# Four modulation steps and the decay arguments move within a two-block diffusion-transformer kernel

## The diff under test

1. The schedule of modulation steps is another. The attention of layer 0 keeps six of its ten products, behind steps 1, 3, 5, 7, 8 and 10; the attention of layer 1 has six as before, but other segments; segments 2 to 5 of the second block's modulation are computed in the SSD head loop, behind heads 3 to 6, with their loads behind that of z in the ring and ahead of those of `w_out_2`. The turn of (2, 1) is done at the start of the second block.
2. The differences of the SSD heads are made by VectorE (`head_args`, four instructions and a signal) in place of four ScalarE Relus; the rows come in pool D in place of A; ScalarE exponentiates in two instructions in place of one.
3. A level's product is merged by a masked multiply and an add, in place of one `copy_predicated`.

```diff
--- before.py
+++ after.py
@@ -97,10 +97,11 @@
 
 
     early = [((0, 0), None), ((0, 1), (0, 0)), (None, (0, 1))]
-    first = {0: ((0, 2), None), 1: ((0, 3), None), 2: ((0, 4), (0, 3)), 3: ((0, 5), (0, 4)), 5: ((1, 0), None), 6: ((1, 1), (1, 0)),
-             7: ((1, 2), (1, 1)), 8: ((1, 3), None), 9: ((1, 4), (1, 3)), 10: ((1, 5), None), 11: (None, (1, 4))}
-    second = {0: ((2, 0), None), 1: ((2, 1), (2, 0)), 2: ((2, 2), (2, 1)), 3: ((2, 3), None), 4: ((2, 4), (2, 3)), 5: ((2, 5), (2, 4))}
-    return early, {0: first, 1: second}
+    first = {1: ((0, 2), None), 3: ((0, 3), None), 5: ((0, 4), (0, 3)), 7: ((0, 5), (0, 4)),
+             8: ((1, 0), None), 10: ((1, 1), (1, 0)), 11: (None, (1, 1))}
+    second = {0: ((1, 2), None), 1: ((1, 3), None), 2: ((1, 4), (1, 3)), 3: ((1, 5), (1, 4)), 4: ((2, 0), None), 5: ((2, 1), (2, 0))}
+    last = {3: ((2, 2), None), 4: ((2, 3), None), 5: ((2, 4), (2, 3)), 6: ((2, 5), None), 7: (None, (2, 4))}
+    return early, {0: first, 1: second, 2: last}
 
 
 class Tally:
@@ -336,7 +337,6 @@
         cum_s = sb("ssd_prefix_sums", 514)
         spare = X[:, 2:4, :].rearrange("p t n -> p (t n)")
         dt_rows, a_rows = spare[:, 0:512], spare[:, 512:1024]
-        back_cols = small[:, 72:88]
         decays = spare[:, 1024:2048].rearrange("p (n t) -> p n t", n=4)
         cols = area(23048, 224)
         BT = area(23272, 2, P)
@@ -379,6 +379,8 @@
                  (lambda r: slot_view(r)[:, :, 272:304], big(w, B_LR, B_Z)))
             for c0 in (B_Q, B_V, B_R, B_Z):
                 load_cols(w, c0, c0 + 512)
+            for step in LATE_STEPS[2].values():
+                load_mod_step(*step)
             for n in range(2):
                 load_cols(A["w_out_2"][0], 512 * n, 512 * n + 512)
             for c0 in range(0, D_FF, 512):
@@ -392,6 +394,7 @@
 
         def pe_block2(pe, T, next_slot, release, turn, turn_streams, dense, broadcast_gate, mod_step):
             due = T.step
+            mod_step(None, (2, 1))
             pe.wait_ge(S("xn_ready"), due("xn_ready", 2 + TILES))
             turn_streams(xn, range(TILES))
             pe.wait_ge(S("hT_ready_dve"), due("hT_ready_dve", 4))
@@ -558,10 +561,10 @@
             def row_out(h):
 
                 for row in (h, 8 + h):
-                    pe.wait_ge(S("freeA"), due("freeA"))
-                    b = bank_of("A", T.n["freeA"])
+                    pe.wait_ge(S("freeD"), due("freeD"))
+                    b = bank_of("D", T.n["freeD"])
                     pe.matmul(b[:, 0:258], ident[0:16, row:row + 1].to_broadcast([16, P]), cum_s[0:16, 0:258],
-                              start=True, stop=True).then_inc(S("fullA"), 1)
+                              start=True, stop=True).then_inc(S("fullD"), 1)
 
             row_out(0)
             row_out(1)
@@ -596,6 +599,8 @@
                 mm.then_inc(S("fullA"), 1)
                 if h in (1, 2):
                     next(own)
+                if h in LATE_STEPS[2]:
+                    mod_step(*LATE_STEPS[2][h])
 
             broadcast_gate(2, 0, 1)
             pe.wait_ge(S("o_ready"), due("o_ready"))
@@ -853,23 +859,20 @@
                         dve.wait_ge(S("freeD"), due("freeD"))
                         continue
                     mask = C("twice") if l == 0 else C("levels", 7, P)[:, l - 1, :]
+                    mask = mask.unsqueeze(1).to_broadcast([P, 4, P])
                     src = b[:, :].rearrange("p (n i) -> p n i", n=4)
-                    dst = att[:, par, :].rearrange("p (n i) -> p n i", n=4)
-                    if l == 0:
-                        dve.tensor_tensor(dst, src, mask.unsqueeze(1).to_broadcast([P, 4, P]), ALU.mult).then_inc(S("freeD"), 1)
-                    else:
-                        dve.copy_predicated(dst, mask.bitcast(mybir.dt.int32).unsqueeze(1).to_broadcast([P, 4, P]), src).then_inc(S("freeD"), 1)
+                    dst = att[:, par, :] if l == 0 else lev_tmp
+                    dve.tensor_tensor(dst.rearrange("p (n i) -> p n i", n=4), src, mask, ALU.mult).then_inc(S("freeD"), 1)
                     dve.wait_ge(S("freeD"), due("freeD"))
+                    if l:
+                        dve.tensor_tensor(att[:, par, :], att[:, par, :], lev_tmp, ALU.add).then_inc(S("dve_step"), 1)
+                        dve.wait_ge(S("dve_step"), due("dve_step"))
 
             level_args(1)
             dve.wait_ge(S("fullD"), due("fullD"))
             b = bank_of("D", T.n["fullD"])
             dve.tensor_copy(cols, b[:, 0:224]).then_inc(S("freeD"), 1)
             dve.wait_ge(S("freeD"), due("freeD"))
-            for j in range(2):
-                signal = "head_cols_ready" if j else "dve_step"
-                dve.tensor_scalar(back_cols[:, 8 * j:8 * j + 8], cols[:, 80 * j + 40:80 * j + 48], -1.0, None, ALU.mult).then_inc(S(signal), 1)
-                dve.wait_ge(S(signal), due(signal))
             dve.wait_ge(S("xs_ready"), due("xs_ready"))
             dve.memset(SG, 0.0).then_inc(S("dve_step"), 1)
             dve.wait_ge(S("dve_step"), due("dve_step"))
@@ -959,6 +962,23 @@
             def col(j, n):
                 return cols[:, 80 * j + n:80 * j + n + 1]
 
+            def head_args(h):
+                s = seg[:, h % 2, :]
+                dve.wait_ge(S("fullD"), due("fullD"))
+                b = bank_of("D", T.n["fullD"])
+                dve.tensor_scalar(s[:, 0:256], b[:, 1:257], col(0, 16 + h), 0.0, ALU.subtract, ALU.min).then_inc(S("dve_step"), 1)
+                dve.wait_ge(S("dve_step"), due("dve_step"))
+                dve.tensor_scalar(s[:, 256:384], b[:, 129:257], col(1, 16 + h), 0.0, ALU.subtract, ALU.min).then_inc(S("freeD"), 1)
+                dve.wait_ge(S("freeD"), due("freeD"))
+                dve.wait_ge(S("fullD"), due("fullD"))
+                b = bank_of("D", T.n["fullD"])
+                dve.tensor_scalar(s[:, 384:512], b[:, 0:128], col(0, 40 + h), 0.0, ALU.subtract, ALU.max).then_inc(S("dve_step"), 1)
+                dve.wait_ge(S("dve_step"), due("dve_step"))
+                dve.tensor_scalar(s[:, 512:768], b[:, 0:256], col(1, 40 + h), 0.0, ALU.subtract, ALU.max).then_inc(S("freeD"), 1)
+                dve.wait_ge(S("freeD"), due("freeD"))
+                dve.memset(flag, 0.0).then_inc(S("seg_ready"), 1)
+                dve.wait_ge(S("seg_ready"), due("seg_ready"))
+
             def head_weights(h):
                 dve.wait_ge(S("seg_exp_ready"), due("seg_exp_ready"))
                 w = W[:, h % 3, :]
@@ -977,6 +997,8 @@
                 dve.tensor_tensor(w2, w2, s2, ALU.add).then_inc(S("w_ready"), 1)
                 dve.wait_ge(S("w_ready"), due("w_ready"))
 
+            head_args(0)
+            head_args(1)
             for t in range(2):
                 dve.wait_ge(S("fullD"), due("fullD"))
                 b = bank_of("D", T.n["fullD"])
@@ -990,6 +1012,10 @@
             start_norm(8, 128)
             for h in range(8):
                 head_weights(h)
+                if h < 6:
+                    head_args(h + 2)
+                if h in LATE_STEPS[2]:
+                    mod_step(*LATE_STEPS[2][h])
                 if h:
                     continue
 
@@ -1202,26 +1228,13 @@
                 act.wait_ge(S("rstd_ready"), due("rstd_ready"))
 
             def head_exp(h):
-
-                if h > 1:
-                    act.wait_ge(S("w_ready"), h - 1)
+                act.wait_ge(S("seg_ready"), due("seg_ready"))
                 s = seg[:, h % 2, :]
-                act.wait_ge(S("fullA"), due("fullA"))
-                b = bank_of("A", T.n["fullA"])
-                act.activation(s[:, 0:256], b[:, 1:257], ACT.Relu, scale=-1.0, bias=cols[:, 16 + h:17 + h]).then_inc(S("act_step"), 1)
+                act.activation(s[:, 0:384], s[:, 0:384], ACT.Exp).then_inc(S("act_step"), 1)
                 act.wait_ge(S("act_step"), due("act_step"))
-                act.activation(s[:, 256:384], b[:, 129:257], ACT.Relu, scale=-1.0, bias=cols[:, 96 + h:97 + h]).then_inc(S("freeA"), 1)
-                act.wait_ge(S("freeA"), due("freeA"))
-                act.wait_ge(S("fullA"), due("fullA"))
-                b = bank_of("A", T.n["fullA"])
-                act.activation(s[:, 384:512], b[:, 0:128], ACT.Relu, bias=back_cols[:, h:h + 1]).then_inc(S("act_step"), 1)
-                act.wait_ge(S("act_step"), due("act_step"))
-                act.activation(s[:, 512:768], b[:, 0:256], ACT.Relu, bias=back_cols[:, 8 + h:9 + h]).then_inc(S("freeA"), 1)
-                act.wait_ge(S("freeA"), due("freeA"))
-                act.activation(s, s, ACT.Exp, scale=-1.0).then_inc(S("seg_exp_ready"), 1)
+                act.activation(s[:, 384:768], s[:, 384:768], ACT.Exp, scale=-1.0).then_inc(S("seg_exp_ready"), 1)
                 act.wait_ge(S("seg_exp_ready"), due("seg_exp_ready"))
 
-            act.wait_ge(S("head_cols_ready"), due("head_cols_ready"))
             head_exp(0)
             head_exp(1)
             root(8)
```

## The computation

```python
for l in range(2):                                   # first_block, DEPTH = 2
    mod   = silu_c  @ w_ada[l] + b_ada[l]            # six segments of 1024 columns
    mod_c = silu_cc @ w_ada[l] + b_ada[l]
    sh1, sc1, g1, sh2, sc2, g2 = split(mod, 6)
    h = modulate(rms_norm(x, norm1_g[l]), sh1, sc1)
    x = x + g1 * mixer(h, hc)                        # DFT mix, global and window attention
    h = modulate(rms_norm(x, norm2_g[l]), sh2, sc2)
    x = x + g2 * expert_choice_ffn(h)                # 16 experts
x = rms_norm(x, final_g)

m = split(silu(c) @ w_mod + b_mod, 6)                # second_block, one layer
h = modulate_2(rms_norm_2(x, norm_mix_pre), m[0], m[1])
y = hybrid_mixer(h_ctx, h)                           # GLA scan (4 heads) and SSD scan (8 heads), both directions
x = x + m[2] * rms_norm_2(y, norm_mix_post)
x = x + m[5] * rms_norm_2(swiglu(modulate_2(rms_norm_2(x, norm_ffn_pre), m[3], m[4])), norm_ffn_post)

# in the SSD scan, per head and direction
seg  = cum[:, :, None] - cum[:, None, :]
lmat = exp(where(mask, seg, -inf))
scores = einsum("bihn,bjhn,bijh->bhij", cc, bc, lmat)
```

## The kernel as it stood

| | |
|---|---|
| time before, median of 3 | 2517.76 us (2506.43 to 2517.99) |
| profiled execution, its time | 2506.43 us |
| its span | 2504.5 us |
| granted TensorE clock, mean | 0.927 |
| attention of layer 0 | about 165 to 281 us of the span |
| attention of layer 1 | about 1198 to 1263 us |
| GLA levels | about 2079 to 2127 us |
| SSD heads | about 2127 to 2187 us |

### One profiled run, no edit

One profiled execution on the slowest core, in us unless ns is written; L12 is line 12 of the kernel. 1 busy time (PEld: TensorE's weight loads), 2 busy tenths in 40 slices (PEclk: granted clock), 3 DMA queues, 4 the chain that ended last, 5 costly groups with the idle time before them and its releaser, 6 DMA issues.

```text
span 2504.5 us, 20916 instructions
## 1 busy us (share of the span) xinstructions
PE 2145.7 (86%) x8394; PEld 1011.3 (40%) x8394; DVE 722.7 (29%) x1666; ACT 353.2 (14%) x720; POOL 0.2 (0%) x4
## 2 busy tenths in 40 slices
PE   4989899998888888969899788888885988759997
PEld 2445444445333233335444332222222454528863
DVE  3266111145112121244611311111113557541001
ACT  1045200013000000011510110000000231501000
POOL 0000000000000000000000000000000000000000
PEclk9999999998999899989999798999898988779999
DMA  8229622211999999952656279999998110121432
GB/s 329 80 82 364 225 77 92 94 40 72 410 429 428 429 429 427 427 236 101 263 183 205 89 325 429 428 430 428 427 426 343 34 67 34 67 84 68 163 131 76
DMA packets 106386, 593.16 MB, mean 237 GB/s; under 512 B 8139, under 2 KB 11931, under 8 KB 81587
## 3 DMA queue, kind: packets, MB, share of 16 engines
q1 hardware_dynamic: 102576, 583.42, 58.0%
q10 hardware_dynamic: 3715, 8.42, 0.9%
HBM read 590.77 MB, written 1.05 MB: 236 GB/s over the span
## 4 chain that ended last, share of the span: by engine, by line
PE 71%; DMA 17%; DVE 7%; ACT 2%; issue 2%; ACTq 1%; DVEq 0%; SPq 0%
PE bank L1350 22%; PE bank L1647 17%; DMA weight_ring<-in_w_up_e 13%; PE bank L627 6%; PE bank L1299 4%; PE bank L405 3%; PE bank L645 3%; PE bank L1674 3%; PE bank L1316 2%; PE bank L1518 2%; PE bank L464 2%; PE bank L1635 2%; DMA weight_ring<-in_w_ada 1%; DMA arena<-in_w_up_e 1%; PE bank L1596 1%
## 5 line engine op out<-in xcount | busy, mean ns | idle before, releaser
L1647 PE MATMUL bank<-weight_ring,arena 128*64 128x512 f32 (+1 forms) x1664 | 502.4, 651 | 115.2 <-DMA weight_ring<-in_w_up_e 92.3
L1350 PE MATMUL bank<-weight_ring,arena 128*128 128x512 f32 (+1 forms) x1360 | 577.1, 587 | 7.4 <-issue 2.5
L1350 PEld LDWEIGHTS bank<-weight_ring,arena 128*128 128x128 f32 x1360 | 259.6, 191 | 320.9 <-issue 311.4
L1647 PEld LDWEIGHTS bank<-weight_ring,arena 128*64 128x64 f32 (+1 forms) x1664 | 144.5, 134 | 381.9 <-issue 376.6
L1299 PE MATMUL bank<-const,arena 128*128 128x128 f32 (+4 forms) x824 | 124.1, 306 | 97.5 <-DVE arena L1828 48.5
L1647 PE MATMUL bank<-arena 128*64 128x512 f32 (+1 forms) x384 | 182.8, 632 | 17.8 <-DMA weight_ring<-in_w_up_e 13.0
L1674 PE MATMUL bank<-weight_ring,arena 128*64 128x512 f32 (+1 forms) x800 | 177.8, 593 | 0.5 <-DMA weight_ring<-in_w_down_e 0.5
L1299 PEld LDWEIGHTS bank<-const,arena 128*128 128x128 f32 (+4 forms) x824 | 108.8, 178 | 147.7 <-issue 64.1
L627 PE MATMUL bank<-arena,weight_ring 128*128 128x256 f32 x704 | 154.6, 383 | 1.0 <-DVE small L1876 1.0
L2505 ACT ACTIVATE arena<-bank 64x512 f32<-64x512 f32 (+1 forms) x64 | 37.7, 589 | 823.9 <-PE bank L1647 823.9
L627 PEld LDWEIGHTS bank<-arena,weight_ring 128*128 128x128 f32 x704 | 135.3, 192 | 20.3 <-DVE small L1876 1.4
(11 more groups left out here) (339 smaller groups left out, 1552.0 us busy)
## 6 DMA issues: line engine op xcount, KB each, us to landing
weight_ring<-in_w_gate_e SPq DMA_DIRECT2D x52, 2048.0 KB, 15.4
weight_ring<-in_w_up_e SPq DMA_DIRECT2D x52, 2048.0 KB, 12.3
weight_ring<-in_w_down_e SPq DMA_DIRECT2D x50, 2048.0 KB, 12.3
weight_ring<-in_w_ada SPq DMA_DIRECT2D x24, 2048.0 KB, 12.2
weight_ring<-in_w_in SPq DMA_DIRECT2D x23, 2048.0 KB, 8.5
arena<-in_w_down_e SPq DMA_DIRECT2D x14, 2048.0 KB, 15.4
arena<-in_w_gate_e SPq DMA_DIRECT2D x12, 2048.0 KB, 16.1
arena<-in_w_up_e SPq DMA_DIRECT2D x12, 2048.0 KB, 15.0
```

What stands on the lines that cost most here:

```text
L1350: mm = pe.matmul(b[:, 0:c1 - c0], lhs[:, k, t * P:t * P + P], slot_view(r)[:, k, c0:c1], start=(k == 0), stop=(k == ks - 1))
L1647: mm = pe.matmul(banks_[n][c:c + R, :], xgT[:, KH * half + k, e, 0:R], wide(r)[:, k, n * 512:n * 512 + 512], start=(half == 0 and k == 0), ...
```

## Measured

The edit cost 1.0% of the run time.

The changed kernel takes 2540.6 us in the median (2538.87 to 2544.02) against 2516.27 us before: a ratio of 1.0105, 95% interval 1.0081 to 1.013. It is slower by 24.3 us; 2524 us was forecast, with a range up to 2540 us.

A forecast was written before the change was run, and what follows sets the result against it. Stage times add on one serial path, with PE near the limit in the first attention and DVE becoming it in the levels; -24 + 2 + 4 + 3 + 21 = +6 us gave 2524 us, range 2505 to 2540 us.

The forecast's parts named there:

- what the first attention gives back: First attention, PE close to the limit: four fewer mod steps take 24 us off, 18 of PE and half its idle 11.
- what the modulation steps cost in the head loop: Head loop of block 2: each mod step adds 3.6 us of PE and 1.4 of DVE, about 5.2 us each, 21 us.
- the rival that the forecast named at a gain of 34 us: First attention held by DMA more than PE; with half the head loop's mod steps hidden, 2503 us; chance of faster 0.15.
- The levels: Levels: multiply and add for each copy_predicated, about 0.72 us more, twice a level; DVE becomes the limit, about 4 us.
- The differences on VectorE: Heads: DVE gains four subtractions, about 1.65 us a head, partly in its idle time: 3 us.
- The attention of layer 1: Second attention: keeps six mod steps, with slightly dearer turnings, 2 us more.
- The loads keep up: Head loop: the loads of the moved mod steps just keep up through a ring of four.

## Afterwards

### Why the forecast was wrong

The forecast was a sum of +6 us, and the kernel lost 24.3. Two of its terms failed: what the first attention gives back was put too high by 9.5 to 13.5 us, and what the modulation steps cost in the head loop too low by 6 to 10 us. A mod step is the product of one segment of modulation on TensorE (32 matmuls) and its take, the two VectorE instructions that bring the product out of PSUM; a turn, on TensorE, puts an earlier segment into columns.

**The main cause of the outcome.** Four mod steps of the second block's modulation were put into the loop of the SSD heads, where their latency adds in full. The schedule alone, in the kernel before, made it 26 us slower (2539.64 against 2513.59 us), as much as the whole change (24.3 us). In the trace of the changed kernel VectorE waits for the mod product, takes it (1.4 us), and only then forms the weights of the next head (2.7 us), for which TensorE waits. So mod product, take, weights and head product follow each other, 9.1 us for the first and 11.3 to 12.2 us for the other three where a head took 2.99, and the head stage grows from 56.1 to 88.9 us. With only VectorE's take put one head later, all else equal, the kernel took 2529.79 us and the first two heads with their mod steps 5.67 and 5.87 us: 8 to 11 us of the loss are this order. The Trainium skill, "DVE: scalar operands, raw-bit mode, write accounting and state across instructions", section "Flops that outlive an instruction", says that VectorE's queue is one in-order queue; the trace agrees, as the weights at 2174.75 us start only when the take at 2174.03 us is done, though nothing in them needs it.

**What the mod steps cost in the head loop: 21 us forecast, 27 to 31 us measured.** This step failed. The schedule alone made the heads 30.7 us longer (86.8 against 56.1 us), and against the changed kernel without its schedule (62.0 us) they are 26.9 us longer. The forecast added 5.2 us a step, product and take, to a loop of 2.99 us in which it counted the head's own product as a link. The overlap was wrong: before, a head product ran beside the weights of the next head (2178.72 to 2180.69 us, weights from 2178.91 us), and TensorE then waited 1.02 us for them. In the changed kernel the mod product stands behind the head product on TensorE, and the next weights behind the take on VectorE, so the head product became a link of its own: 1.03, 1.97, 1.25 and 1.97 us, 6.2 us in all. The second miss is the size of the mod product, put at 3.6 us as in the attention, where TensorE is nearly always busy. Three of the four took 5.71, 5.13 and 5.94 us, 5.9 us more in all, each behind PE gaps of over 3 us; the granted clock was 0.61 of full speed from 2202.9 to 2208.9 us, a mixture of the levels of 1.2 and 2.4 GHz, and 0.93 in the attention. With the take one head later the first two products took 3.64 us, so it is the gaps, and not the place, that made them slow. The Trainium skill, "TensorE: Matmul & The Clock Gate", section "What's actually happening", says that the throttled clock is the default state and that activity releases it; the traces agree, with 0.70 and 0.61 granted in the products behind the gaps. A turn of 1.9 us stands in the chain as well, but VectorE takes the product beside it, so it adds only about 0.6 us. From the fourth head product to the last, 13.9 us became 44.7, 7.7 us a step. The turn left over for the last head and the stage behind it add 3.1 us more, and the output projection 1.5 us; the forecast had neither.

**What the first attention gives back: 24 us forecast, 10.5 to 14.5 measured.** This step failed too. TensorE's busy time, 104.76 of 116 us, was read as the limit, and each removed step was priced at its full matmul time, plus half the idle time. TensorE's busy time did fall, by 16.0 us (98.37 to 82.32 us from the first value product on), near the 18 forecast; but its idle time rose, from 9.0 to 14.5 us, where half of it had been expected to go. With no mod step at all the attention still takes 78.0 us from its first value product, with TensorE busy for 55.53 us: VectorE waits 25.6 us there for scores, ScalarE 21.7 us for value products and TensorE 18.5 us for ScalarE, a chain through the three engines. A mod step costs 3.1 us there (six steps, 18.8 us), less than its 3.6 us of matmuls and its turn, as part of it fills gaps. DMA was not the main limit, the rival that the forecast named at a gain of 34 us: TensorE waited 4.5 us for weights in this stage before and not at all after. A high busy share of an engine that has been handed filler says little about what the stage needs without the filler.

**The levels: 4 us forecast, 3.4 measured.** This step was right, and with the schedule left out it is 2.4 us. The masked multiply takes about as long as the predicated copy did, and the add is 0.69 us more, twice a level. VectorE then becomes the limit: a level goes from 5.27 to 6.2 us, and PE, which had no gap, waits 0.85 us in each for the decays that VectorE scales:

```profile
2100.41 1.71 PE L421 MATMUL bank<-arena 64*128 64x128 f32 x16 [0.85 <-DVE arena L847]
```

**The differences on VectorE: 3 us forecast.** Without the new schedule they cost 5.9 us in the heads, since a late head goes from 2.99 to 4.72 us, bound by VectorE; in the changed kernel 2.2 us are left of it, as VectorE waits for mod products anyhow. The forecast lies between the two. The attention of layer 1, priced at 2 us, did not change (61.1 and 60.9 us).

**The loads keep up: right, but only just.** No product in the heads of the changed kernel waits for DMA. With the take one head later, PE waited 4.80 and 2.27 us for `w_mod`: four steps need 16.8 MB through a ring of four slots. The heads of that kernel are still 18 us longer than with the old schedule; 7.1 us of it are these two waits and 4.8 us the slower products behind them. How the rest divides between TensorE's and VectorE's added work was not measured.

### What to carry to other kernels

Filler work costs what its place makes of it: 3.1 us in a long chain of three engines that leaves TensorE gaps, 7.7 us in a short loop between two engines, for the same matmuls. Before moving work into a loop that looks idle, write down the in-order queue of each engine there: the small instruction that takes the filler's result must not stand ahead of what the loop itself waits for. To price the stage that the work leaves, ask how long it lasts with none of it, for the busy share of the engine that runs the filler does not tell.

### What the runs showed of the hardware

The same 32 matmuls of a mod step mostly took 3.64 us where PE had no gap of 3 us ahead of them, and between 5.13 and 5.94 us in a loop where PE idles over 3 us a head. It is not only so behind waits for VectorE: in the attention of the kernel before, one product behind a wait of 3.30 us for DMA took 4.91 us. Here is the granted clock (the number ahead of the DMA share) in two stretches of the changed kernel, each mostly one such product:

```profile
2190.90:2196.00 5.10, 5.10 (x34) 1.19 (x33) 0.56 (x3) 1.32 (x3) 0.00 (x0) 0.70 1.03 417
2202.90:2208.90 6.00, 5.92 (x33) 1.29 (x32) 0.00 (x0) 0.28 (x1) 0.00 (x0) 0.61 0.99 368
```

A wait of over 3 us for VectorE is thus paid a second time, with 1.5 to 2.3 us in the product behind it. A predicated copy of 128x512 out of PSUM and a masked multiply of the same size took about the same time, 0.73 and 0.69 us.
